# Projections of a transformer layer as single float32 products instead of three rounded ones

**Profiler page.** How to read it: one execution, slowest core, us unless ns; L and a number is a source line. 1 busy time by engine, 2 the same in 40 slices (tenths; PEclk the granted TensorE clock), 3 DMA queues, 4 the chain that set the end, 5 groups by cost and what they waited for, 6 DMA issues and landing times.

```text
span 1012.9 us, 14649 instructions
## 1 busy us (share of the span) xinstructions
PE 920.9 (91%) x5895; PEld 614.1 (61%) x5907; DVE 413.5 (41%) x893; ACT 275.1 (27%) x453; POOL 270.8 (27%) x243
## 2 busy tenths in 40 slices
PE   1899999999999999999989999999998889888885
PEld 1689999986999998997643443344433333333331
DVE  2401066526553237678853333333323232322327
ACT  1454344361766487442320000000000000000110
POOL 7455410050443335650101111111111111111204
PEclk9999999999999999999997999999999999999998
DMA  9962436538468773296698999999999999999992
GB/s 323 329 133 83 81 86 129 113 98 250 148 215 226 159 258 135 93 365 266 237 410 324 404 425 423 426 425 426 425 426 425 425 427 427 426 425 424 425 351 77
DMA packets 61549, 295.67 MB, mean 292 GB/s; under 512 B 7577, under 2 KB 9249, under 8 KB 48634
## 3 DMA queue, kind: packets, MB, share of 16 engines
q1 hardware_dynamic: 50568, 277.41, 74.2%
q10 hardware_dynamic: 4914, 9.28, 2.6%
q0 software_dynamic: 6016, 8.26, 2.4%
HBM read 291.55 MB, written 14.70 MB: 302 GB/s over the span
## 4 chain that ended last, share of the span: by engine, by line
PE 56%; DMA 30%; DVE 8%; ACT 3%; issue 2%; POOL 1%; SPq 0%; ACTq 0%; POOLq 0%; DVEq 0%
DMA ring<-in_w_exp_up 19%; PE bank L1518 14%; PE bank L1152 7%; PE bank L1541 7%; PE bank L1154 6%; PE bank L1153 6%; DMA ring<-in_w_in 4%; PE bank L1103 2%; DMA ring<-in_w_cond 2%; DMA cond_slot<-in_w_cond 2%; DMA expert_inputs<-hf 1%; DMA ring<-in_w_branch_a 1%; PE bank L1508 1%; DVE hf L2097 1%; PE bank L1212 1%
## 5 line engine op out<-in xcount | busy, mean ns | idle before, releaser
L1518 PE MATMUL bank<-ring,hf 128*64 128x512 f32 x992 | 218.9, 593 | 18.0 <-DMA ring<-in_w_exp_up 18.0
L613 POOL TENSOR_TENSOR w_lo<-ring,w_hi 128x1024 fp32r<-128x1024 f32 x62 | 150.8, 2444 | 227.6 <-ACT w_hi L826 227.5
L1152 PE MATMUL bank<-h_hi,w_hi 128*128 128x320 f32 x576 | 182.7, 317 | 3.9 <-ACT vb L767 2.0
L1154 PE MATMUL bank<-h_hi,w_lo 128*128 128x320 f32 x576 | 178.0, 309 | 0.0
L1518 PEld LDWEIGHTS bank<-ring,hf 128*64 128x64 f32 x992 | 75.5, 137 | 158.3 <-issue 147.9
L1013 ACT ACTIVATE hf<-bank 64x512 f32<-64x512 f32 x31 | 18.3, 589 | 432.6 <-PE bank L1518 432.6
L1541 PE MATMUL bank<-ring,he 128*64 128x512 f32 x512 | 134.5, 673 | 0.6 <-DVE he L2101 0.5
L1153 PE MATMUL bank<-h_lo,w_hi 128*128 128x320 f32 x384 | 118.6, 309 | 0.0
L1152 PEld LDWEIGHTS bank<-h_hi,w_hi 128*128 128x128 f32 x576 | 108.1, 188 | 10.3 <-issue 3.5
L1154 PEld LDWEIGHTS bank<-h_hi,w_lo 128*128 128x128 f32 x576 | 108.1, 188 | 0.0
L2097 DVE TENSOR_TENSOR hf<-hf,bank 64x512 f32<-64x512 f32 x31 | 21.4, 690 | 200.1 <-ACT hf L1013 200.1
(11 more groups left out here) (406 smaller groups left out, 1270.1 us busy)
## 6 DMA issues: line engine op xcount, KB each, us to landing
ring<-in_w_exp_down SPq DMA_DIRECT2D x32, 2048.0 KB, 30.2
ring<-in_w_exp_gate SPq DMA_DIRECT2D x31, 2048.0 KB, 29.2
ring<-in_w_exp_up SPq DMA_DIRECT2D x31, 2048.0 KB, 31.8
ring<-in_w_in SPq DMA_DIRECT2D x15, 2048.0 KB, 13.9
cond_slot<-in_w_cond SPq DMA_DIRECT2D x9, 2048.0 KB, 8.4
ring<-in_w_cond SPq DMA_DIRECT2D x3, 2048.0 KB, 19.9
ring<-in_w_branch_b SPq DMA_DIRECT2D x2, 2048.0 KB, 10.4
ring<-in_w_branch_a SPq DMA_DIRECT2D x2, 2048.0 KB, 10.2
```

Of the source, the lines that this page charges most:

```text
L613: pool.tensor_tensor(w_lo_of[slot][:, :, c], raw[:, :, c], w_hi[:, :, c].bitcast(F32), ALU.subtract)\
L1152: mm(b, hi[:, k, c], x_hi[:, k, :], start=(k == 0), stop=False)
L1154: last = mm(b, lo[:, k, c], x_hi[:, k, :], start=False, stop=(k == KT - 1))
L1518: last = mm(bank[1][64 * q:64 * q + 64, :], xg[:, k % 4, k // 4, :], ring[s + q][:, k * FF:k * FF + FF], start=(k == 0), stop=(k == KT - 1 ...
```

**Timings so far.**

- time, median of 3 runs: 1012.75 us (1011.97 to 1017.71)
- the profiled execution: time; span: 1014.68 us; 1012.9 us
- mean granted TensorE clock: 0.975 of full speed
- TensorE matmul busy: 920.9 us (91%)
- VectorE, ScalarE, GpSimd busy: 413.5, 275.1, 270.8 us
- weight rounding on ScalarE (L826): 76 of 1,051 ns
- weight remainders on GpSimd (L613): 62 of 2,444 ns
- HBM traffic: 302 GB/s over the span
- chain that ended last, by engine: PE 56%, DMA 30%, DVE 8%, ACT 3%, POOL 1%

**Reference program.**

```python
h = layer_norm(x) * (1 + scale_m) + shift_m            # scale, shift, gate = silu(c) @ w_cond
proj = h @ w_in                                        # 1024 x 8208, split into:
qa, ka, va, ga, lra, qb, kb, vb, gate_a, gate_b = split(proj)
oa = rms_norm(gated_linear_attention(qa, ka, va, log_sigmoid(lra @ w_a2 + b) / 16)) * silu(ga)
ob = stick_breaking(qb, kb, vb)     # weights: exp(log_sigmoid(z) - sum of softplus(z) of later keys)
mix = (sigmoid(gate_a) * (oa @ w_branch_a) + sigmoid(gate_b) * (ob @ w_branch_b)) @ w_out
x = layer_norm(alpha * x + gate_m * mix)
h2 = layer_norm(x) * (1 + scale_f) + shift_f
y = layer_norm(alpha * x + gate_f * experts(h2))       # 32 experts, two per token
```

**Patch.** The projections, the `lra` group, the output matrix and the softplus sums of stick-breaking multiply float32 tiles directly, one product where there were three (two for the softplus sums, whose triangular factor is exact). All rounded copies and remainders, and the instructions and semaphores for them, are gone. The weights are read from the ring buffers as they land; the dense ring has three buffers, and the extra buffer is gone. Filler products (`idle_products`) in the `lra` group and ahead of stick-breaking are gone. The first expert's three chunks are each issued when the last dense chunk in their buffer has been used. One exponential step is spread over two groups.

```diff
-DENSE_RING = 2
-HI_SLOT, COND_SLOT = 2, 3
+DENSE_RING = 3
+COND_SLOT = 3
...
-            sp.wait_ge(S["proj_ready"], group_index("ba", KT - 1) + 1)
-            expert_chunk(0, 0, 0)
+            last_use = {DENSE[i][2]: consumed(i) for i in range(ND)}
+            for q in sorted(range(3), key=lambda q: last_use[q][1]):
+                sp.wait_ge(*last_use[q])
+                expert_chunk(0, q, q)
             expert_chunk(2, 2, 5)
             sp.wait_ge(S["stored"], 32)
             expert_chunk(1, 0, 6)
             sp.wait_ge(*consumed(ND - 2))
-            expert_chunk(0, 1, 1)
             expert_chunk(1, 1, 7)
             sp.wait_ge(*consumed(ND - 1))
-            expert_chunk(0, 2, 2)
             expert_chunk(1, 2, 8)
             expert_chunk(2, 0, 3)
...
-            def three(b, c, hi, lo, x_hi, x_lo, first=False, ready=None):
+            def products(b, w, x, first=False, ready=None):
 
                 for k in range(KT):
                     if first:
-                        pe.wait_ge(S["h_pool" if k % 2 else "h_dve"], k // 2 + 1)
+                        pe.wait_ge(S["h_act" if k % 2 else "h_dve"], k // 2 + 1)
                     if ready:
                         pe.wait_ge(S[ready], k + 1)
-                    mm(b, hi[:, k, c], x_hi[:, k, :], start=(k == 0), stop=False)
-                    mm(b, hi[:, k, c], x_lo[:, k, :], start=False, stop=False)
-                    last = mm(b, lo[:, k, c], x_hi[:, k, :], start=False, stop=(k == KT - 1))
-                    if first and k:
-                        idle_products(bank[6], 1)
+                    last = mm(b, w[:, k, :], x[:, k, :], start=(k == 0), stop=(k == KT - 1))
                 return last
...
-                z, s = bank[4 + h % 4], (sp_hi[h % 2], sp_lo[h % 2])
+                z, part = bank[4 + h % 4], sp_[h % 2]
                 pe.wait_ge(S["sp_ready"], h + 1)
-                for part in s:
-                    mm(z[:, :], tri_r[:, :], part[:, :], start=False, stop=False, skip_group_check=True)
-                for i, part in enumerate(s):
-                    mm(z[:, 128:256], ones_r[:, :], part[:, 256:384], start=False, stop=False, skip_group_check=True)
-                    last = mm(z[:, 384:448], ones_r[:, :], part[:, 448:512], start=False, stop=(i == 1), skip_group_check=True)
+                mm(z[:, :], neg_tri[:, :], part[:, :], start=False, stop=False, skip_group_check=True)
+                mm(z[:, 128:256], neg_ones[:, :], part[:, 256:384], start=False, stop=False, skip_group_check=True)
+                last = mm(z[:, 384:448], neg_ones[:, :], part[:, 448:512], start=False, stop=True, skip_group_check=True)
                 last.then_inc(S["rest_ready"], 1)
...
-            idle_products(bank[3], 10)
-            pe.wait_ge(S["h_moved"], 1)
+            pe.wait_ge(S["kb_padded"], 1)
...
                 if n < 2:
-                    pe.wait_ge(S["wo_lo"], 4 + 4 * c)
+                    pe.wait_ge(*arrived(ND - 2 + c))
+                w = ring[OUT_SLOTS[c]][:, :].rearrange("p (k n) -> p k n", k=KT)
                 for k in range(KT):
                     if n == 0:
-                        pe.wait_ge(S["m_lo_ready"], k + 1)
-                    mm(b, m_hi[:, k, TC[t]], out_hi[c][:, k, :], start=(k == 0), stop=False)
-                    mm(b, m_lo[:, k, TC[t]], out_hi[c][:, k, :], start=False, stop=False)
-                    last = mm(b, m_hi[:, k, TC[t]], out_lo[c][:, k, :], start=False, stop=(k == KT - 1))
+                        pe.wait_ge(S["m_ready"], k + 1)
+                    last = mm(b, gta[:, k, TC[t]], w[:, k, :], start=(k == 0), stop=(k == KT - 1))
                 close(last)
```

More of the change, by code:

```diff
@@ L56 @@
 OUT_SLOTS = (7, 8)
-EXTRA_SLOT = RING
 NORM_BANKS = ((3, 4), (5, 6), (3, 4))
@@ L90, in project @@
         if i % 4 == 0:
-            chunk(matrix, first + i * P, EXTRA_SLOT if (name, i) == ("va", 0) else None)
+            chunk(matrix, first + i * P)
             weight[0] = len(chunks) - 1
@@ L131 @@
 PROJECTIONS = [n for n, g in enumerate(GROUPS) if g[0] not in EXTRA + ("lra", "out")]
-LEVEL_FEATS = range(6, 6 + 2 * (LEVELS - 1))
 def group_index(name, i):
     return [g[:2] for g in GROUPS].index((name, i))
[L139 to L146, removed]
 def taken_count(upto, engine):
@@ L190, in build @@
         wts = sb("wts", [P, 2, 3])
[L192 to L196, removed]
+        ring = [sb(f"ring{i}", [P, CW]) for i in range(DENSE_RING)]
         s1 = ExitStack()
@@ L209, in build @@
         s0 = sb("s0", [P, GH, DV], F32, s1)
-        s1_ = ExitStack()
-        w_lra_hi = sb("w_lra_hi", [P, KT, RANK], F32R, s1_)
-        s1_.close()
         sb("gap", [P, 1280], F32, s1)
[L214 to L217, removed]
+        hT = sb("hT", [P, KT, T], F32, s1)
         on = sb("on", [P, 3, D], F32, s1)
-        s1_ = ExitStack()
-        h_lo1 = sb("h_lo1", [P, KT, T], F32R, s1_)
-        s1_.close()
         obT = sb("obT", [P, KT, T], F32, s1)
@@ L234, in build @@
         ab = [sb(f"ab{i}", [P, 512], F32, s1) for i in range(2)]
-        s1_ = ExitStack()
-        sp_lo = [sb(f"sp_lo{i}", [P, 512], F32R, s1_) for i in range(2)]
-        s1_.close()
         sp_ = [sb(f"sp{i}", [P, 512], F32, s1) for i in range(2)]
         wgt = [sb(f"wgt{i}", [P, 512], F32, s1) for i in range(2)]
-        s1_ = ExitStack()
-        w_lra_lo = sb("w_lra_lo", [P, KT, RANK], F32R, s1_)
-        s1_.close()
         w_lra = sb("w_lra", [P, KT, RANK], F32, s1)
@@ L253, in build @@
         vtmp = [sp_[0][:, 0:T], ab[0][:, 0:T]]
-        ob_hi, ob_lo = h_hi, h_lo1
         ket = la
@@ L267, in build @@
         gtb = sb("gtb", [P, KT, T], F32, s2)
-        oa_hi = sb("oa_hi", [P, KT, T], F32R, s2)
-        h_lo2 = oa_hi
+        sb("gap2", [P, KT, T], F32, s2)
         s2_ = ExitStack()
         cond_slot = sb("cond_slot", [P, CW], F32, s2_)
-        sp_hi = [sb(f"sp_hi{i}", [P, 512], F32R, s2_) for i in range(2)]
-        tri_r = sb("tri_r", [P, P], F32R, s2_)
-        ones_r = sb("ones_r", [P, P], F32R, s2_)
         s2_.close()
-        oa_lo = sb("oa_lo", [P, KT, T], F32R, s2)
+        sb("gap3", [P, KT, T], F32, s2)
         kbtok = sb("kbtok", [P, 3, D], F32, s2)
@@ L283, in build @@
         s3.close()
-        ring += [sb(f"ring{i}", [P, CW]) for i in range(DENSE_RING + 1, RING)]
-        ring.append(extra)
-        w_lo_of = {0: w_lo[0], 1: w_lo[1], EXTRA_SLOT: w_lo[2]}
+        ring += [sb(f"ring{i}", [P, CW]) for i in range(DENSE_RING, RING)]
         x1 = sb("x1", [P, 3, D])
@@ L343, in build @@
         bank = [ctx.enter_context(nc.psum_tensor(f"bank{i}", [P, 512], F32)) for i in range(8)]
-        names = """const_ready rows_in x_in lra_in misc_in vecs_in x1_in cols_t silu_ready mod_ready xn_ready xn_t xt_ready
-            h_dve h_act h_pool hi_ready lo_pool lo_dve lra_hi lra_lo h_moved ob_hi_ready ob_lo_ready cond_in
+        names = """const_ready rows_in x_in lra_in kb_padded misc_in vecs_in x1_in cols_t silu_ready mod_ready xn_ready xn_t xt_ready
+            h_dve h_act cond_in
             proj_ready taken_act taken_dve xla_ps la_ready b_ps b_ready dec_ready exp_ready pd_ready lev_ps
@@ L350, in build @@
             ck_ready z_ready l_ready sp_ready rest_ready w_ready o_ready o_taken kb_t kb_tok on_ready on_t
-            wo_hi wo_lo oa_ready oa_hi_ready oa_lo_ready sig_ready m_ready m_hi_ready m_lo_ready norm_ready
+            oa_ready sig_ready m_ready norm_ready
             norm_t hf_out gathered0 gathered1 gathered2 sidx_ready h2_dve h2_act lg_ps lg_ready ex_in ex_out rank_in rank_ps rep_in count_ps hb_t hb_ready
@@ L358, in build @@
         S = {n: sem(n) for n in names}
-        chunk_in = [sem(f"chunk_in{i}") for i in range(RING + 1)]
+        chunk_in = [sem(f"chunk_in{i}") for i in range(RING)]
         class Chain:
@@ L397, in build @@
                "out": a["w_out"][0]}
[L399 to L405, removed]
         def fin_bank(t, c):
@@ L601, in _ @@
             pool.nop().then_inc(S["const_ready"], 1)
[L603 to L625, removed]
             pool.wait_ge(S["proj_ready"], group_index("va", 3) + 1)
-            pool.memset(kb[:, :, T:T + 64], 0.0)
-            rest(PROJECTIONS.index(group_index("bb", 0)) + 3)
+            pool.memset(kb[:, :, T:T + 64], 0.0).then_inc(S["kb_padded"], 1)
             pool.wait_ge(S["o_ready"], KT)
@@ L634, in _ @@
             pool.dma_start(x1[0:64, 2, :], a["x_sample"][0]).then_inc(S["x1_in"], 16)
-            rest(PROJECTIONS.index(group_index("ba", 0)) + 3)
+            pool.wait_ge(S["proj_ready"], group_index("bb", 4) + 1)
             pool.dma_start(w_route[:, :, 0:NG], a["w_group"][0].rearrange("(k p) n -> p k n", p=P)).then_inc(S["x1_in"], 16)
             pool.dma_start(w_route[:, :, NG:NG + E], a["w_router"][0].rearrange("(k p) n -> p k n", p=P)).then_inc(S["x1_in"], 16)
-            rest(PROJECTIONS.index(group_index("ba", 0)) + 4)
             pool.dma_start(b_route[:, 0:NG], a["b_group"][0].partition_broadcast(P)).then_inc(S["x1_in"], 16)
```

(107 more changed lines are left out.)

35 lines of the change are left out of this document (removed).

**Forecast.** The prediction took TensorE to bound the kernel between 46 and 442 us. Its terms, 66 + 4 + 1 - 10 - 8 - 4 - 7, summed to +42 us, so about 1055 us, range 1035 to 1078.

**Outcome.** Slower: a run takes 6.0% more time than it did.

The kernel after takes 1074.18 us (median of 4 runs, 1073.29 to 1076.61), before 1013.44 us (median of 4 runs). The ratio is 1.060 (95% interval 1.056 to 1.063): 61 us slower. The profiled execution after took 1076.61 us, its span is 1074.7 us, 61.8 more than the span before.

What follows compares the result with a forecast made beforehand.

Steps and rivals of the forecast that it cites:

- The main mechanism: Projection groups on TensorE: eight float32 products replace 24 rounded ones, 4.34 us per group against 3.52, +66 us.
- One term: Output matrix: its remainders came late, so single float32 products would take 42 us, -10 us.
- Groups: 80 projection groups on TensorE: 0.82 us more per group with eight float32 products, +66 us.
- Softplus sums: Softplus sums: 2,816 column steps for 1,408 at some 0.01 per product, about +4 us.
- Roundings, waits and fillers: Roundings before the first projection and a few waits on remainders, about -8 us; filler products, -4 us.
- the low-rank group: Low-rank group: float32 products raise its cost like the projection groups, +1 us.
- The output matrix: Output matrix, read as 442.39 until 494.58 us with late remainders: 48 float32 products take 42 us, -10 us.
- Expert loads against the row store: After the output matrix: 4 MB no longer loaded there, against the 14.92 us row store on the chain, perhaps -7 us.
- The work of the other engines lies beside the path: Vector, scalar and Pool work that goes away is mostly beside the path; no size given.
- The opposing case: Projections: 16 records are 16 products' worth, 0.28 us per float32 product, 2.2 us per group, about 895 us; faster by over 1%: 0.05.

**Why the time rose by 61 us, and where the prediction was off.**

The main cause is the price of a product on TensorE. A product of 320 columns in float32 takes two records of 0.271 us, 0.541 us together; three products of rounded tiles took 3 x 0.147 = 0.441 us. That is 0.10 us per K tile and 0.81 us per group of eight, 65 us for the 80 groups at this steady pace. Counted from start to start in the two traces, with the first products of each group, the 80 groups took 288 us of TensorE before and 349 after, 61 us more. Between the first group and the output matrix TensorE was busy nearly all the time before as after (401.6 of 412.2 us, 467.2 of 471.9), so this went straight into the time: the stretch grew from 412.2 to 471.9 us. That the columns set the price, and not the weight loads or the buffers, was shown by cutting each product into two of 160 columns, with twice the weight loads (0.137 us a record, 1081.11 us in all, where the kernel after took 1074.18) and by using two of the three buffers (1075.50 us). No run changed the groups alone; the output matrix and the softplus sums, changed alone in the kernel before, cost 4.6 and 4.9 us, which leaves some 51 of the 61 for the groups, less the waits and fillers that came back.

The prediction was +42 us, 1055 in a range of 1035 to 1078; the measured 1074.18 lies near the upper end of the range. The main mechanism held. One term had the wrong sign; that the time still fell inside is owed to the width of the range. Point by point:

- **Groups, forecast +66 us: right** (61 to 65 measured). The pace was read from another float32 product in the kernel (16 records for eight products of 128 columns in 1.78 us) and scaled by columns. It forecast 4.34 us for a group; 4.33 was measured.
- **Softplus sums, forecast +4: right in kind, and the sum behind it does not come out.** The 1,408 further column steps per head that it named are 0.59 us at 2.4 GHz, 9.4 us for sixteen heads. In the traces two heads take 2.66 us instead of 1.84, 6.6 for sixteen: the rounded products took more than their columns, 0.92 us a head where 1,408 columns are 0.59. Changed alone in the kernel before, the sums cost 4.9 us (3.1 to 6.6).
- **Roundings, waits and fillers, forecast -12 with +1 for the low-rank group: about right.** From the first group to the start of the output matrix TensorE's idle time fell from 12.2 to 4.7 us (1.8 of it directly ahead of the output matrix), the filler products there took 2.3 us less, and the stretch ahead of the first group, with the low-rank group in it, became 0.5 us shorter: -10.3 together.
- **The output matrix, forecast -10: this step failed.** The prediction took the row "DVE m_lo" at 442.39 us of the chain as the start of the output matrix. TensorE was still at the branch projections there, until 458.6 us. The output matrix began at 460.5 and took 33.9 us at the pace of its products; 41.4 us as single products is +7.5. Changed alone in the kernel before it made the time 4.6 us (3.0 to 6.3) longer. By the traces this term was 17.5 us off, most of the 19 us between the forecast 1055 and the measured 1074; the other errors nearly cancel (the groups came out some 5 us lower, the softplus sums and the stretch after the output matrix some 6 us higher).
- **Expert loads against the row store, forecast -7: the store left the chain, but the first gather gained nothing from it; the size stays open.** From the output matrix to the end the profile has 3.1 us less. With the old order of the loads put back in the kernel after, the store of 15.27 us was on the chain again and the kernel took 1078.83 us, +4 with overlapping intervals. The term counted on the store alone, but the first gather of expert rows also needs an index from VectorE, which ends nearly as late. In the profile of the kernel after this index was itself late (32.4 us after the output matrix, 30.1 in the seven profiles with a full clock in the router), since TensorE was granted 0.63 to 0.70 of its full clock there: the gather came 33.6 us after the output matrix, before 31.7. In two further profiles with early loads and a full clock in the router it came after 31.3 us, and the stretch took 511.5 and 513.7 us, against 515.4 to 518.5 in four profiles with the old order. What shortens the rest of it is not shown.
- **The work of the other engines lies beside the path: right, for this TensorE time.** 362 us of busy time on three engines went, and TensorE's idle time up to the output matrix fell by 7.5 us. But it was not far from the path: with the two remainder products left out and their operands still made, the kernel fell by 69 us and not by the 188 that TensorE's products would have given, and TensorE waited on GpSimd, VectorE and ScalarE.
- **The opposing case, two records as two products (895 us), is refuted**: the records of one product are two, and a product took 0.541 us, not 0.28.

The rounding was not the main cost of the kernel before: TensorE stood idle for 12.2 of the 414 us from the first group to the output matrix, and its products filled the rest. With one rounded product per K tile and no remainders in the projections the kernel took 923.23 us (ratio 0.9105), faster than both, for a result that is rounded.

**What to carry to other kernels.**

Price a change of number format on TensorE by passes over the columns, taken from a product of that format in the same trace, and count the records of one product before dividing: here a float32 product takes the time of four passes, in two records, and three rounded products are 18% cheaper (0.441 us against 0.541), whatever work they need elsewhere as long as it stays hidden. Read the start and the end of a stage from TensorE's own timeline: the chain of waits names what ended last, and that can be an engine working for the next stage while TensorE is still in the one before.

**What the runs showed of the hardware.**

A float32 product takes four times its columns at 2.4 GHz plus 3 to 4 ns per record (each of its two records takes twice the columns), from 160 columns to 512 (0.137, 0.271 and 0.431 us a record). A rounded product takes more above its columns: 0.147 us where 320 columns are 0.133.

Some of VectorE's operations were slower while GpSimd subtracted beside them. Two like operations of the kernel before, VectorE first and GpSimd in the second fence:

```profile
378.92 0.43 DVE L1842 CAST sp_hi<-sp 128x512 fp32r<-128x512 f32 x1
...
380.71 2.16 DVE L1842 CAST sp_hi<-sp 128x512 fp32r<-128x512 f32 x1
```

```profile
380.18 4.94 POOL L613 TENSOR_TENSOR w_lo<-ring,w_hi 128x1024 fp32r<-128x1024 f32 x2 [6.00 <-ACT w_hi L826]
```

The cast that fell into GpSimd's 4.94 us took five times as long. So it is with all sixteen of these casts: ten without a subtraction of GpSimd beside them took 0.43 us, six beside one took 1.91 to 2.16. The sum that VectorE makes just before each cast, with one operand read from PSUM (L1839), took 0.67 to 0.69 us either way. The Trainium skill has this in "GPSIMD Engine Reference", section 1. Specifications, which says that GpSimd shares its SBUF interfaces with VectorE; the trace agrees. With GpSimd's subtractions gone the change removes this contention as well, but VectorE was mostly beside the path: all of TensorE's idle time up to the output matrix fell by 7.5 us together.

TensorE's granted clock stayed at 1.00 of 2.4 GHz in the projections of both kernels, also without the filler products. With one rounded product per K tile and the remainders still made, TensorE was busy for 313 of the 410 us between 20 and 430 us, and its granted clock was 0.88 on the mean there. In the router it was 1.00 in the kernel before and between 0.63 and 0.70 for 10 us in the profile of the kernel after.
